# Transposes of keys and values in a pair stage: 128x128 transposes, or 64x64 products on the array's quarters

### Which function is being tuned?

```python
def step(S, inp):
    r_t, w_t, k_t, v_t, a_t, b_t = inp
    sa = jnp.einsum('bhij,bhj->bhi', S, a_t)
    S = S * w_t[:, :, None, :] + sa[..., None] * b_t[:, :, None, :] + v_t[..., None] * k_t[:, :, None, :]
    return S, jnp.einsum('bhij,bhj->bhi', S, r_t)
...
y = (_wkv_scan(r4, dec4[0], kd4[0], v4, -kk, kk * a4[0], reverse=False)
     + _wkv_scan(r4, dec4[1], kd4[1], v4, -kk, kk * a4[1], reverse=True))
```

### What was edited?

Each 128x128 transpose of two chunks by two heads becomes four 64x64 products with the identity, one for each chunk and head. The results lie in a bank for each head (before: a bank for each of the two operands f, and one bank for the values), and ScalarE's evictions write into every second slot of `kb` and `vt`. The number of evictions is as before; the semaphore of each now rises with the last chunk of the second operand.

```diff
@@ -848,16 +848,20 @@
                 else:
                     pe.wait_ge(gram_in, 6 * q + 4)
                 for f in range(2):
-                    for c in range(PAIRS):
-                        last = tp(ps[:, (2, 4)[n] + f, c * P:(c + 1) * P],
-                                  kbn[q % 2][:, n, f, 2 * c:2 * c + 2, :].rearrange("p c s -> p (c s)"), ident)
-                    last.then_inc(tr, 1)
+                    for c in range(NCH):
+                        for h in range(2):
+                            last = mm(ps[rows(c), (2, 4)[n] + h, cell(f, c)], kbn[q % 2][head(h), n, f, c, :],
+                                      ident[head(h), head(h)], start=True, stop=True)
+                            if f == 1 and c == NCH - 1:
+                                last.then_inc(tr, 1)
 
             def transposed_values(q):
 
                 pe.wait_ge(gram_in, 6 * q + 6)
-                for c in range(PAIRS):
-                    last = tp(ps[:, 2, c * P:(c + 1) * P], v_all[:, q, c * P:(c + 1) * P], ident)
+                for c in range(NCH):
+                    for h in range(2):
+                        last = mm(ps[rows(c), 2 + h, cell(0, c)], v_all[head(h), q, c * C:(c + 1) * C], ident[head(h), head(h)],
+                                  start=True, stop=True)
                 last.then_inc(tr, 1)
 
             def from_values(p, j):
@@ -1365,16 +1369,18 @@
 
             def transposed_out(q, n):
 
-                for f in range(2):
-                    act.wait_ge(tr, 5 * q + 2 * n + f + 1)
-                    if n == 0 and f == 0 and q:
+                for h in range(2):
+                    act.wait_ge(tr, 5 * q + 2 * n + h + 1)
+                    if n == 0 and h == 0 and q:
                         act.wait_ge(s_mm, (CPS - 1) * q)
-                    A(kb[:, n, f], chunks(ps[:, (2, 4)[n] + f, :]), ACT.Copy).then_inc(tr_in, 1)
+                    A(split_heads(kb[:, n])[:, :, :, h, :], ps[:, (2, 4)[n] + h, :].rearrange("p (f c s) -> p f c s", f=2, c=PAIRS),
+                      ACT.Copy).then_inc(tr_in, 1)
 
             def values_out(q):
 
                 act.wait_ge(tr, 5 * q + 5)
-                A(vt, chunks(ps[:, 2, :]), ACT.Copy).then_inc(tr_in, 1)
+                A(vt.rearrange("p (c h) i -> p h c i", h=2), ps[:, 2:4, 0:PAIRS * C].rearrange("p h (c i) -> p h c i", c=PAIRS),
+                  ACT.Copy).then_inc(tr_in, 1)
 
             def stage(i):
 
```

### Where does the old version spend its time?

One profiled execution on the slowest core, in us unless ns is written; L12 is line 12 of the kernel. 1 busy time (PEld: TensorE's weight loads), 2 busy tenths in 40 slices (PEclk: granted clock), 3 DMA queues, 4 the chain that ended last, 5 costly groups with the idle time before them and its releaser, 6 DMA issues.

```text
span 1897.5 us, 43522 instructions
## 1 busy us (share of the span) xinstructions
PE 1645.8 (87%) x19140; PEld 1277.2 (67%) x19140; DVE 873.0 (46%) x1151; ACT 728.7 (38%) x1134; POOL 589.6 (31%) x298
## 2 busy tenths in 40 slices
PE   4999857888988887779999999958879599999995
PEld 1777346777766765647777888827757388888884
DVE  2755565577655644263333440065442744444103
ACT  3422333444444422353343332244653544443221
POOL 0433032222211201423333444432103344444442
PEclk8999978999999997989999999979889799999998
DMA  7231000111111001445662332202112032323321
GB/s 309 83 130 45 28 6 4 52 50 36 32 52 49 27 6 69 156 163 197 237 242 79 99 107 100 81 1 67 45 45 67 22 98 90 99 88 107 105 76 45
DMA packets 43876, 160.99 MB, mean 85 GB/s; under 512 B 3664, under 2 KB 18256, under 8 KB 40912
## 3 DMA queue, kind: packets, MB, share of 16 engines
q1 hardware_dynamic: 43728, 158.75, 24.0%
HBM read 156.64 MB, written 2.10 MB: 84 GB/s over the span
## 4 chain that ended last, share of the span: by engine, by line
PE 79%; DVE 11%; ACT 4%; issue 4%; POOL 1%; DMA 1%; ACTq 0%; DVEq 0%; SPq 0%; POOLq 0%
PE ps L538 15%; PE ps L539 15%; PE ps L540 15%; PE ps L814 3%; PE ps L639 2%; PE ps L640 2%; PE ps L641 2%; PE ps L565 2%; DVE x_res L1625 2%; PE ps L806 1%; DVE area L1555 1%; PE ps L654 1%; PE ps L792 1%; PE ps L793 1%; PE ps L1085 1%
## 5 line engine op out<-in xcount | busy, mean ns | idle before, releaser
L2084 POOL TENSOR_TENSOR split_w<-raw_w,split_w 128x1024 fp32r<-128x1024 f32 (+1 forms) x148 | 380.6, 2572 | 730.3 <-ACT split_w L1184 730.3
L539 PE MATMUL ps<-h_lo_pad,split_w 128*128 128x512 f32 x800 | 321.2, 401 | 0.0
L1184 ACT ACTIVATE split_w<-raw_w 128x1024 fp32r<-128x1024 f32 (+1 forms) x148 | 167.2, 1129 | 349.3 <-PE ps L540 349.1
L538 PE MATMUL ps<-h_hi,split_w 128*128 128x512 f32 x704 | 283.4, 403 | 17.4 <-DVE h_lo_pad L1564 17.4
L540 PE MATMUL ps<-h_hi,split_w 128*128 128x512 f32 x704 | 279.7, 397 | 0.0
L538 PE MATMUL ps<-ff_hi,split_w 128*128 128x512 f32 x448 | 178.5, 398 | 8.8 <-DVE h_lo_pad L1564 8.8
L538 PEld LDWEIGHTS ps<-h_hi,split_w 128*128 128x128 f32 x704 | 133.8, 190 | 68.5 <-issue 29.1
L540 PE MATMUL ps<-ff_hi,split_w 128*128 128x512 f32 x448 | 175.6, 392 | 0.0
L539 PEld LDWEIGHTS ps<-h_lo_pad,split_w 128*128 128x128 f32 x800 | 151.9, 190 | 33.6 <-issue 0.5
L1639 DVE SCALAR_TENSOR_TENSOR ffs<-ffs,fcur 128x512 f32<-128x512 f32 x44 | 82.6, 1877 | 176.5 <-ACT ffs L1217 176.5
L1604 DVE TENSOR_TENSOR sx<-sx,ffs 128x512 f32<-128x512 f32 x32 | 22.2, 693 | 291.2 <-ACT ffs L1152 291.2
(11 more groups left out here) (271 smaller groups left out, 3219.1 us busy)
## 6 DMA issues: line engine op xcount, KB each, us to landing
raw_w<-in_ffn_up SPq DMA_DIRECT2D x88, 512.0 KB, 3.6
raw_w<-in_ffn_down SPq DMA_DIRECT2D x32, 704.0 KB, 4.1
late_a<-in_ada_w SPq DMA_DIRECT2D x7, 2048.0 KB, 7.9
late_b<-in_ada_w SPq DMA_DIRECT2D x7, 2048.0 KB, 9.7
o_res<-in_proj_w SPq DMA_DIRECT2D x24, 512.0 KB, 3.5
area<-in_ada_w SPq DMA_DIRECT2D x12, 1024.0 KB, 5.9
area<-in_ada_w SPq DMA_DIRECT2D x4, 2048.0 KB, 21.4
x_res<-in_xT SPq DMA_DIRECT2D x2, 2048.0 KB, 11.4
```

What stands on the lines that cost most here:

```text
L538: mm(bank, wh[:, o:o + P], hi[:, t], start=(t == 0), stop=False)
L539: mm(bank, wh[:, o:o + P], lo[:, t], start=False, stop=False)
L1184: A(split_w[:, r % 2, 0, 0:cols], raw_w[:, r, 0:cols], ACT.Copy).then_inc(w_hi, 1)
L2084: G.tensor_tensor(split_w[:, r % 2, 1, 0:cols], raw_w[:, r, 0:cols], split_w[:, r % 2, 0, 0:cols].bitcast(F32), ALU.subtract).then_inc(w_l ...
```

### How fast was the old version?

| | before |
|---|---|
| median of 3 runs (lowest to highest) | 1899.06 us (1891.37 to 1903.36) |
| span of the profiled execution | 1897.5 us |
| TensorE matmul busy, records | 1645.8 us (87%), 19140 |
| TensorE weight loads busy, records | 1277.2 us (67%), 19140 |
| ScalarE busy, records | 728.7 us (38%), 1134 |
| chain that ended last | PE 79%, DVE 11%, ACT 4%, issue 4% |

### Did it help?

Change in run time: +0.92%.

| | before | after |
|---|---|---|
| median of 7 runs each | 1900.27 us | 1917.84 us |
| ratio to before, 95% interval | | 1.0092 [1.0071, 1.0112] |
| span of the profiled execution | 1897.5 us | 1916.1 us |
| first transpose of keys to last transpose of values | 291.3 to 706.7 us | 294.8 to 727.4 us |

The kernel is slower by about 17.5 us (0.92%), and 17.2 us of the 18.6 us between the two profiled executions lie between the first transpose of the pair loop and the last (432.6 against 415.4 us). One of the seven runs of the kernel after took 3733.22 us; it counts in the median and not in the ratio, and nothing on record explains it.

A forecast was written before the change was run, and what follows sets the result against it. The prediction took the kernel, where the change acts, to be bound by TensorE's order of work, with transposes on the chain of waits. Sum: 1899 - 2 (array time) + 3 (evictions) + 4 (instruction fetch) = 1904 us, range 1890 to 1920.

The forecast's parts named there:

- four terms around 1899 us: Whole kernel: 1899 us, less 2 for array time, plus 3 for evictions, plus 4 for instruction fetch, making 1904 us.
- the charge for bringing more instructions: Pair loop: 60 more products per pair, each with two records and weight loads, must be fetched; 4 us, an estimate.
- 3 us for later evictions: Pair's end: three ScalarE evictions run behind the whole set; next pair's first products wait 0.3 to 0.45 us longer.
- four 64x64 products on the quarters cost a little less array time than one 128x128 transpose: Transposes in each pair: 0.116 against 0.128 us, gaining about 0.09 and 0.19 us per pair, at most 2 us.
- The slower pace that the prediction took for every pair's end: Pair's end: the last twelve transposes' gain stretched by 1.81 / 1.02, to about 0.19 us per pair.
- The other side: Pair loop: issue gaps do not grow, drained quarters give about 0.8 us a pair back; 1893 us, no chance of its own.
- a full price: Issue gaps: every added record costs its 0.0145 us, so the gaps add 16 us.
- the unlikely end: Whole kernel: 1918 us if every added record costs its 0.0145 us; no chance of its own given.

### Why was the prediction right in its direction and 14 us short?

Forecast: slower, 1904 us, from four terms around 1899 us; measured 1917.84 us, inside the range of 1890 to 1920 us. The step that was mis-sized is the charge for bringing more instructions: 4 us, against 14.5 us measured. Two others were off too: 3 us for later evictions, where nothing was lost, and nothing for TensorE's clock, which took 5.9 us.

*The main cause.* TensorE's instructions are brought in blocks of 256, and in the pair loop the median block took 3.9 us, before and after. Each pair now has 280 more TensorE records, a record being one matmul or one weight load in the trace (a 64x64 product leaves two matmul records and two weight loads, and four such products replace a transpose with one of each). The added records are short, so TensorE's own running time for 256 records fell from 3.41 to 3.13 us, and it more often has to wait at a block boundary for the next block: for 53.3 us of the pair loop, before for 38.8. That is 14.5 of the 17.5 us by which the profiled loop grew. The half clock took another 5.9 us, other waits gave 2.3 us back, and running time was the same (335.4 against 335.7 us). That these are waits for instructions is read from their place, one record in every 256, and from their end: 55 of 56 ended 1.2 to 1.6 us after a packet of the instruction queue had landed. Runs support it: with only the first set of keys made by products, the kernel took 1916.20 us, its boundary waits rose by 16.6 us, and its running time did not; with that set's transposes left out altogether it took 1905.42 us and not less than before, since 7.2 us of the 11.4 us saved came back as boundary waits. The rate at which instructions come was not itself changed in any run. The rivals that were run, later evictions of the keys and a shift of the block boundaries, cost nothing that could be measured; they are told below.

*The step that four 64x64 products on the quarters cost a little less array time than one 128x128 transpose (0.116 against 0.128 us), a gain of at most 2 us.* Nearly right: running time fell by 0.3 us in the loop. Start to start, at full clock and in sets without a wait, four products took 0.12 to 0.13 us and one transpose 0.11 to 0.12 us. The slower pace that the prediction took for every pair's end, 1.81 us for eight transposes, was the half clock (granted 0.50); six of the eight pairs had the full clock there. The other side, that full-array transposes drain the array around them and 0.8 us a pair would come back, did not show. The Trainium skill, "TensorEngine Tiling (Array Packing)", section "Key Properties", says that a change of tiling mode drains TensorE; the equal running times show no gain from fewer such changes.

*The step that the evictions of keys by head come later and cost about 3 us.* Wrong. The next pair's first products waited for ScalarE 0.8 us in all before and 1.0 us after, and with only the evictions of the keys changed the kernel took 1900.64 us, ratio 1.0011 [0.9989, 1.0034].

*The step that more instructions must be fetched, charged at 4 us.* The term was the right one and far too small. The same text named a full price, 0.0145 us for each added matmul record and so 16 us, but gave it only to the unlikely end. That this end was put at 1918 us, next to the measured time, is in part luck: with its other terms, 2 us gained and 3 us lost, it adds up to 1916 us, and it holds 3 us of evictions that cost nothing and no clock. The trace of the kernel before told which applied: issue waits of 33.2 us in 45 waits meant that TensorE was using its instructions as fast as they came in much of the loop. A set of eight transposes spends 1.02 us on 16 records, in which the supply can catch up; 32 products spend about as long on 128.

*What the forecast left out.* TensorE's clock. In the loop the trace grants the half clock (1.2 of 2.4 GHz) for 23.9 us before and 41.0 us after. The windows view of the kernel after, 598 to 604 and 604 to 612 us (busy us of each engine, then granted clock, DMA share, GB/s):

```profile
598.00:604.00 6.00, 2.82 (x129) 2.48 (x129) 3.60 (x6) 1.57 (x4) 1.11 (x1) 1.00 0.54 174
604.00:612.00 8.00, 7.65 (x207) 6.69 (x211) 5.21 (x10) 1.58 (x4) 2.54 (x2) 0.57 0.02 4
```

TensorE was busy 2.82 of 6 us, and 2.30 us of the rest were one issue wait; in the 8 us that followed it ran at 0.57. Between 308 and 741 us of this execution the granted clock fell four times, each time during an issue wait of 1.7 to 3.1 us or less than 2 us after its end. A wait for instructions may thus be paid a second time; that the added waits brought about the added half clock was not tested.

*What stays open.* The parts do not add. The first set of keys alone cost 15 us [10, 20], the second set with the values alone 16 us [10, 21], both together 17.5 us [13, 21]. That the tuned kernel happens to have its block boundaries in good places is not borne out: half a block of products whose results nobody reads, put ahead of the loop, gave 1901.13 us, ratio 1.0004 [0.9988, 1.0021]; other shifts were not tried. Cutting other products of the loop narrower, with 288 more records a pair, did not settle it, because it added 30 us of running time. So what one more record costs, and where, is not settled.

### What carries over to other kernels?

In a straight-line stretch of short products, count instructions as well as array time: where the profile shows issue waits that recur every 256 records, TensorE is at the pace at which its instructions come, and work that replaces one instruction by eight can be slower even at equal array time, as it was here. There, a long product of few instructions is cheap, and taking it out may gain nothing. Before making a product narrower, ask what it does to the number of records, and look at the granted clock after each new wait.

### What did the runs show of the hardware that was not expected?

- TensorE's issue waits stand at one record in every 256, all of its records counted: 45 of its 85 waits of any kind before and 56 of 94 after stand there, and no other remainder has more than 2. They end 1.2 to 1.6 us after a packet of the instruction queue has landed.
- Less array work made the kernel slower: without one set of transposes, running time fell by 11.4 us and the kernel took 6.7 us more, with the half clock granted for 47.8 us of the loop instead of 23.9 in the profiled executions.
- Products with 64x128 weights do not get shorter in proportion to their columns: cut from 512 to 64 columns, the same work took 59.0 us instead of 20.4, while full-array products cut from 512 to 128 columns cost almost nothing (the group variances 9.0 us before and 9.3 us after the cut).
